# Gate phase of a decoder step: prompt columns in one matmul of 512, sample rows computed apart in fp32, and a finer order in two earlier stages

## The edit

Three things are done. First, in the gate phase `HT` becomes 512: only prompt columns. A step has two turns (m = 0, 1) of 12 matmuls of 512 columns, each filling one bank; banks are 0, 1 and 4, 5. Copies, sums and activations become one operation of 512 columns per m, and all semaphore counts follow. `TURNS` and the small `act_sample` cuts go.

Second, the 32 sample rows are computed apart from the raw weights: `sample_gates(p)` on PE (32 rows, fp32, four column groups, 16 matmuls of 256 columns in bank 2), `sample_copy` on ACT, `sample_turn(p)` on PE (4 fp32 matmuls with a constant that sums the four groups and turns the result, bank 6), `sample_sigmoid` on ACT and `sample_gated` on DVE. On PE, `sample_gates(p + 1)` stands between the steps PS4 and PS2 of pair p, and `sample_turn(p + 1)` between PS2 and PS3; for pairs 0 and 1 they stand among the 8 groups of pair 0. SP and POOL get a wait for `smp_full`, since the raw weights must have been read before they are overwritten.

Third, in the score stage the dense blocks 5, 6 and 7 are put one by one before scores `HALF + 8`, `+ 10`, `+ 12`; in the sample stage `hi_piece` and `sample_exp(0)` come later in ACT's list.

```diff
-        KEY_PARTS = {HALF + 6: (3, 5), HALF + 8: (5, KD)}
+        KEY_PARTS = {HALF + 6: (3, 5), HALF + 8: (5, 6), HALF + 10: (6, 7), HALF + 12: (7, KD)}
...
-        HT, HS = T // 2, NS // 2
+        HT = SEQ // 2
...
-                    pe.wait_ge(cross_done, sums_of(p) + n + 1)
+                    pe.wait_ge(cross_done, sums_of(p) + m + 1)
...
-                ps = psum_bank(n if j in (P11, P12, PS2) else 4 + n)[:, 0:CW[c]]
-                block_product(ps, seq_of(p, j, m) % NSLOT, comb[j], c, j in (P11, PS1, PS2, PS3))
+                ps = psum_bank(m if j in (P11, P12, PS2) else 4 + m)
+                block_product(ps, seq_of(p, j, m) % NSLOT, comb[j], j in (P11, PS1, PS2, PS3))
...
+            def sample_gates(p):
+                ...
+                for m in range(2):
+                    n = raw_of(p, m)
+                    pe.wait_ge(wr_landed[n], 16 * ((2 * p + m) // 4 + 1))
+                    for r in range(2):
+                        for g in range(4):
+                            ins = pe.matmul(s8_parts[32 * g:32 * g + NS, FU * m:FU * m + FU], h8[:, 4 * r + g, :],
+                                            wraw[n][:, 4 * r + g, :], start=r == 0, stop=r == 1, skip_group_check=True)
+                ins.then_inc(smp_full, 1)
+            def sample_turn(p):
+                pe.wait_ge(s8_act, 3 * p + 2)
+                pe.wait_ge(a8_done, p)
+                for m in range(2):
+                    for ds in range(2):
+                        at_ = (2 * m + ds) * NS
+                        ins = pe.matmul(s8_turned[:, at_:at_ + NS], s8_rows[m][:, P * ds:P * ds + P], k128["sum_q"],
+                                        start=True, stop=True)
+                ins.then_inc(smp_full, 1)
...
             for p in range(1, PAIRS):
                 for j in range(STEPS):
-                    for n in range(4):
-                        feed_block(p, j, n)
+                    for m in range(2):
+                        feed_block(p, j, m)
...
+                    if p + 1 < PAIRS and j == PS4:
+                        sample_gates(p + 1)
+                    if p + 1 < PAIRS and j == PS2:
+                        sample_turn(p + 1)
...
                     pair = 2 * g + j0 // 2
+                    if pair >= 1:
+                        next_piece(*sample_group(2 * pair - 1))
                     staged(*sample_group(2 * pair))
                     decay_logits(pair)
-                    if pair == 2:
-                        sample_exp(0)
                     if pair >= 1:
                         softplus(pair - 1)
-                    staged(*sample_group(2 * pair + 1))
+                    staged(*sample_group(2 * pair + 1), split=pair == GH - 1)
                 copy_out(mbS[g], bank("mb", g)[:, 0:NKS], "mb", g)
+                if g == 1:
+                    sample_exp(0)
...
-                for n in range(5):
-                    if n < 4:
-                        second_sum(p, n)
-                    if n >= 1:
-                        sum_12(p, n - 1)
+                for m in range(2):
+                    second_sum(p, m)
+                for m in range(2):
+                    sum_12(p, m)
```

More of the change, by code:

```diff
@@ L1705, in _ @@
                     h2_tile(NT - 1)
+                if g in (1, 4):
+                    sample_gates(g // 4)
+                if g in (2, 5):
+                    sample_turn(g // 5)
             for p in range(1, PAIRS):
                 for j in range(STEPS):
-                    for n in range(4):
-                        feed_block(p, j, n)
-                        if p == PAIRS - 1 and j == PS3 and n == 0:
-                            pe.wait_ge(sum_done, sums_of(PAIRS) - 4)
+                    for m in range(2):
+                        feed_block(p, j, m)
+                        if p == PAIRS - 1 and j == PS3 and m == 0:
                             sample_down(0)
+                    if p + 1 < PAIRS and j == PS4:
+                        sample_gates(p + 1)
+                    if p + 1 < PAIRS and j == PS2:
+                        sample_turn(p + 1)
             for q in range(len(KCS)):
@@ L2148, in weight_hi @@
                 if p > 0 and j in (PS1, PS2, PS3, P22):
-                    act.wait_ge(w_t_done, sums_of(p) + 2 * (PS1, PS3, PS2, P22).index(j) + m + 1)
+                    act.wait_ge(w_t_done, w_sums_of(p) + 2 * (PS1, PS3, PS2, P22).index(j) + m + 1)
                 ks, ds = block_of(j) if p > 0 else FIRST_W[j]
@@ new lines, in first_copy, with fifth_copy @@
+            def first_copy(p, m):
+                act.wait_ge(ff_full, ff_count(p, P11, m))
+                if p >= 2:
+                    act.wait_ge(cross_done, sums_of(p) - 1 + m)
+                act.activation(e1[m], psum_bank(m), ACT.Copy).then_inc(copy_done, 1)
+            def fifth_copy(p, m):
+                act.wait_ge(ff_full, ff_count(p, PS1, m))
+                act.wait_ge(a_done, a22_rows(p - 1))
+                act.activation(e5[m], psum_bank(4 + m), ACT.Copy).then_inc(copy_done, 1)
@@ new lines, in first_act, with second_sum, sum_12 @@
+                v.wait_ge(t_done, a_base(p) + 1)
+                v.tensor_tensor(act11, psum_bank(1), sg_a, ALU.mult).then_inc(a_done, 1)
+            def second_sum(p, m):
+                v.wait_ge(copy_done, sums_of(p) + m + 1)
+                v.wait_ge(ff_full, ff_count(p, PS2, m))
+                v.tensor_tensor(e1[m], psum_bank(m), e1[m], ALU.add).then_inc(sum_done, 1)
+            def sum_12(p, m):
+                v.wait_ge(sum_done, sums_of(p) + m + 1)
+                v.tensor_tensor(cx[m], psum_bank(4 + m), e1[m], ALU.add).then_inc(cross_done, 1)
@@ L3156, in _ @@
                     gated(p, 2, act22, e5[0], e5[1], sg_a)
-                for n in range(4):
-                    sum_21(p, n)
+                    sample_gated(p + 1)
+                for m in range(2):
+                    sum_21(p, m)
                 if not last:
```

334 lines of the change are left out of this document (157 added, 177 removed).

## The program it belongs to

```python
def _trunk_layer(x, ...):
    h = _rmsnorm(x, g_mix)
    ... = _project(h, w_in, ...)            # one wide input projection
    o_g = ...                               # gated linear attention
    o_d = dsa_fn(q_d, k_d, v_d, q_i, w_i, k_i, rel_bias)   # indexer scores, top-k, sparse attention
    x = x + (sigmoid(gate_g) * y_g + sigmoid(gate_d) * y_d) @ w_o
    hf = _rmsnorm(x, g_ffn)
    x = x + (silu(hf @ w_ffn_gate) * (hf @ w_ffn_up)) @ w_ffn_down     # D_FF = 2816
    return x, ...
xp = _trunk_layer(x_prompt, ...)            # 1024 rows
xs = _trunk_layer(x_sample, ...)            # 8 * 4 = 32 rows
```

## Where the time went without the edit

| what | value |
|---|---|
| median of 3 runs | 1898.52 us |
| profiled execution | 1899.55 us, span 1897.7 us |
| PE busy | 1862.9 us (98%) |
| PE weight loads | 1701.7 us (90%) |
| DVE busy | 1153.3 us (61%) |
| ACT busy | 717.0 us (38%) |
| POOL busy | 843.2 us (44%) |

### Profiler output for the unedited kernel

How to read it: one execution, slowest core, us unless ns; L and a number is a source line. 1 busy time by engine, 2 the same in 40 slices (tenths; PEclk the granted TensorE clock), 3 DMA queues, 4 the chain that set the end, 5 groups by cost and what they waited for, 6 DMA issues and landing times.

```text
span 1897.7 us, 33399 instructions
## 1 busy us (share of the span) xinstructions
PE 1862.9 (98%) x12841; PEld 1701.7 (90%) x12841; DVE 1153.3 (61%) x2313; ACT 717.0 (38%) x1309; POOL 843.2 (44%) x674
## 2 busy tenths in 40 slices
PE   6999999999999999999999999999999999999998
PEld 6689999998898888888889988999999999988887
DVE  5699999344555433466664522756666556475658
ACT  5443222323333356455553212443333333333335
POOL 3252222423322241111013220477888876798866
PEclk9999999999999999999999999999999999999999
DMA  5132332322222263355554341232233222465423
GB/s 176 29 98 82 120 112 80 102 80 79 80 66 71 74 190 103 144 195 184 191 196 152 113 158 49 95 130 84 90 107 127 96 84 84 173 236 177 139 67 125
DMA packets 167396, 224.77 MB, mean 118 GB/s; under 512 B 11272, under 2 KB 122670, under 8 KB 166478
## 3 DMA queue, kind: packets, MB, share of 16 engines
q1 hardware_dynamic: 161262, 203.88, 31.6%
q0 software_dynamic: 5984, 18.82, 2.9%
HBM read 152.87 MB, written 67.34 MB: 116 GB/s over the span
## 4 chain that ended last, share of the span: by engine, by line
PE 47%; DVE 1%; issue 1%; DMA 1%; ACT 0%; POOL 0%; SPq 0%; DVEq 0%; ACTq 0%
PE lgt L1656 5%; PE lgt L1653 5%; PE lgt L1655 4%; PE ring L1188 4%; PE ring L1190 4%; PE ring L1189 4%; PE ring L1656 3%; PE ring L1653 3%; PE ring L1655 3%; PE lgt L1691 2%; PE lgt L1693 2%; PE lgt L1695 2%; PE ring L1691 1%; PE ring L1693 1%; PE ring L1695 1%
## 5 line engine op out<-in xcount | busy, mean ns | idle before, releaser
L1188 PE MATMUL ring<-n_hi,piece_hi 128*128 128x352 f32 (+1 forms) x1304 | 432.8, 332 | 1.6 <-ACT arena L1745 0.9
L1190 PE MATMUL ring<-n_hi,piece_lo 128*128 128x352 f32 (+1 forms) x1304 | 421.0, 323 | 0.0
L1189 PE MATMUL ring<-n_lo,piece_hi 128*128 128x352 f32 (+1 forms) x1304 | 420.2, 322 | 0.0
L3274 POOL TENSOR_TENSOR piece_lo<-piece_whole,piece_hi 128x1024 fp32r<-128x1024 f32 (+2 forms) x48 | 105.8, 2205 | 502.0 <-ACT piece_hi L1758 501.9
L1745 ACT ACTIVATE arena<-ring 128x352 f32<-128x352 f32 (+6 forms) x358 | 147.4, 435 | 388.6 <-PE ring L1190 287.5
L3444 POOL TENSOR_TENSOR weight_lo<-weight_raw,weight_hi 128x512 fp32r<-128x512 f32 x152 | 224.8, 1497 | 111.0 <-ACT weight_hi L2151 109.9
L1188 PEld LDWEIGHTS ring<-n_hi,piece_hi 128*128 128x128 f32 (+1 forms) x1304 | 245.5, 188 | 9.1 <-issue 5.9
L1189 PEld LDWEIGHTS ring<-n_lo,piece_hi 128*128 128x128 f32 (+1 forms) x1304 | 246.2, 189 | 0.5
L1190 PEld LDWEIGHTS ring<-n_hi,piece_lo 128*128 128x128 f32 (+1 forms) x1304 | 245.2, 188 | 0.4
L2498 DVE TENSOR_SCALAR_CACHE_REDUCE arena<-arena 128x384 uint8<-128x384 f32 (+6 forms) x224 | 190.6, 874 | 1.4 <-DVE arena L2498 0.2
L3471 POOL TENSOR_TENSOR down_lo<-down_raw,down_hi 128x512 fp32r<-128x512 f32 x79 | 129.7, 1672 | 42.1 <-ACT down_hi L2247 42.0
(11 more groups left out here) (408 smaller groups left out, 4778.5 us busy)
## 6 DMA issues: line engine op xcount, KB each, us to landing
piece_whole<-w_in SPq DMA_DIRECT2D x54, 512.0 KB, 3.6
projected_rows<-arena SPq DMA_DIRECT2D x44, 528.0 KB, 2.7
rows_raw<-ffn_rows SPq DMA_DIRECT2D x21, 768.0 KB, 5.0
arena<-projected_rows SPq DMA_DIRECT2D x12, 1056.0 KB, 6.0
weight_raw<-w_ffn_gate SPq DMA_DIRECT2D x11, 1024.0 KB, 5.3
weight_raw<-w_ffn_up SPq DMA_DIRECT2D x11, 1024.0 KB, 7.5
down_raw<-w_ffn_down SPq DMA_DIRECT2D x3, 3072.0 KB, 10.4
arena<-projected_rows SPq DMA_DIRECT2D x16, 528.0 KB, 3.6
```

The source lines that it names most:

```text
L1188: pe.matmul(out, lhi, rhi, start=first, stop=False)
L1189: pe.matmul(out, lhi, rlo, start=False, stop=False)
L1190: return pe.matmul(out, llo, rhi, start=False, stop=last)
L3274: ins = g.tensor_tensor(lo, raw, hi, ALU.subtract)
```

## A guess before measuring

PE's instruction stream was taken as the path. Gate phase -29.6 + 21.5 + 2.0 + 17.5 + 1.5 = +12.9, earlier stages -2.9: +10.0 us, so 1908.5 us; 8-in-10 range 1897 to 1920.

## Measured

Change in run time: +0.52%.

The changed kernel takes 1908.69 us, the median of 6 runs (1906.42 to 1910.29), against 1898.72 of the kernel before on the same chip (6 runs, 1896.41 to 1900.66). The ratio is 1.0052, 95% interval 1.0042 to 1.0063: slower by 10.0 us, where 1908.5 us were forecast. The profiled execution took 1906.59 us, its span is 1904.9.

A forecast was written before the change was run, and what follows sets the result against it.

The forecast's parts named there:

- Matmuls of 512 columns: Gate phase: matmuls pace like the down projection's, 0.2269 us each, so a step takes 5.45 us; 29.6 us saved.
- B: Gate matmuls pace like the output projection's, 0.2323 us, so the saving falls by 10.1: 1918.5 us; chance 0.12.
- E: All 1872 prompt matmuls fall to the 2.4 GHz level, 0.2133 us, 25.5 us less: 1883 us; chance 0.08.
- rival F: Gaps in the gate phase pull the granted clock down for 3.4 us per pair: 1925 us; chance 0.03.
- The sample rows: Gate phase, PE's stream: sample_gates costs 1.95 us per pair, 21.5 for 11 pairs; sample_turn 1.0 us, 2.0 for pairs 0 and 1.
- The wait before PS3: Gate phase: PE waits at PS3 for DVE's sum_12, queued behind both second_sum; 1.75 us per pair, 17.5 in ten pairs.
- Nothing late at P12 and PS4: Gate phase: ACT's copies reach P12 and PS4 in time, with 1.9 and 1.4 us left; cost nothing.
- rival C: POOL's block sums end later, ACT's copy for PS4 comes 0.6 us late in ten pairs: +6, 1914.5 us; chance 0.10.
- The start of the phase: Gate phase start: PE waits 0.8 us at the first turn, ACT is about 0.7 later in pair 1; 1.5 us cost.
- The score stage: Dense parts one at a time remove most of DVE's 1.74 us standstill: 1.5 us gained (0 to 2).
- The sample stage: ACT's new order removes PE's waits of 0.51 and 0.87 us: 1.4 gained; nothing removes the 1.2 GHz stretch there.
- rival D: No measurable change: early stages give -7, both waits and clock stretches gone, or only the turn precedes PS3; 1900 to 1904, chance 0.20.

The follow-up runs named there:

- experiment 1: The kernel after with DVE's list alternating, each second_sum followed by its own sum_12: 1896.69 us, ratio 0.9997 to the kernel before.
- (2): The kernel before with all four second_sum of a pair put ahead of the four sum_12 on DVE: 1912.31 us, ratio 1.0069.
- experiment 3: The kernel after with half of sample_gates, 8 in place of 16 matmuls per pair: 1898.11 us, ratio 0.9994 to the kernel before.
- the gate part alone: The kernel after with the change's third part (score and sample stage) undone: 1909.72 us, ratio 1.0056 to the kernel before.
- ACT's order alone: The kernel before with only hi_piece and sample_exp(0) later in ACT's list in the sample stage: 1895.32 us, ratio 0.9984.
- experiment 4: The kernel after with alternating DVE sums and sample_turn of pairs 2 to 10 moved next to the following sample_gates: 1900.55 us, ratio 1.0011 to the kernel before.

## Afterwards

### Why the prediction was right

**PE's stream is the path: held.** What an edit took from it or put into it came back in the gate phase's length: -9.4 us where -9.8 were expected (experiment 1), +12.9 where +12.5 were (2), -8.2 where -10.2 were (3, where the distances say -9.5).

**Matmuls of 512 columns, 0.2269: held** (0.2267). The saving is 78 x (5.83 - 24 x 0.2267) = 30.4 us, 29.6 forecast. Rivals B and E fall with it, and rival F with the granted clock of 1.00 in the pair's window. The Trainium skill's rule ("TensorE: Matmul & The Clock Gate", "Wait — 56ns, not 53.3ns?") would have 215.8 ns; the trace, with 226.7, doesn't agree in this phase either.

**The sample rows, 1.95 forecast: 2.07 measured.** 11 x 2.07 = 22.7 in place of 21.5. The forecast took two thirds of `sample_down`'s 2.92 us, as if all of it grew with the number of records. The traces have 1.21 us for 16 records (experiment 3), 2.07 for 32 and 2.92 for 48: 0.86 for each 16, and 0.35 that are paid at every stop. In these 0.35 are 0.1 on the way out of the stream (0.32 from start to start, 1358.69 to 1359.01) and 0.1 on the way back; the earlier trace rows have the way out as well, 1652.73 where the prediction reckoned with 1652.64. The turn was 0.90 where it stood open, in place of 1.0.

**The wait before PS3, 1.75 forecast: 1.79 measured,** 17.9 us in ten pairs. Experiments 1 and 2 show its cause by taking it out and by putting it in elsewhere. The upper bound of 3.0 rested on PSUM sums slowed by POOL; they took 0.69 everywhere.

**Nothing late at P12 and PS4: held but for once.** P12 of pair 1 waits for ACT's copy, as shown above; the nine pairs behind it have no such wait, and rival C falls.

**The start of the phase, 1.5 forecast: 0.5.** Its first half, 0.8 us at the first turn, was wrong: ACT's two splits end at 1220.4 and the sample copies behind them at 1221.0, before PE's first turn at 1221.46; I had taken their place from the old list, where they ended at 1226.05. Its second half, 0.7 us because ACT is later in pair 1, is the wait at P12 there, 0.5. The terms as measured, -30.4 + 22.7 + 1.8 + 17.9 + 0.5 = +12.5, leave 0.1 of the 12.6.

**The score stage, 1.5 forecast: 0.35.** This is the step that was mis-sized most: I counted the pause in front of DVE's twelve operations as lost, but the scores behind the spread blocks come later too, and half of what the pause lost went into the twelve.

**The sample stage, 1.4 forecast: 1.4 by the order, and more by the clock.** The stage took 82.45 to 82.52 us in the three profiles with the old order and two half-clock stretches, 80.80 with the old order and one (the gate part alone), 79.17 to 79.43 in the four with the new order and one, and 77.74 to 77.75 in the three with the new order and none. The order gives 1.4: PE's waits for the key copies, 0.5 and 0.9 us, are in all four profiles with the old order and in none of the seven with the new. A stretch costs 1.6 to 1.7 by the differences of these lengths, and 1.4 in experiment 3, whose 79.17 us have it at 730 us instead of 702. "Nothing in the change removes it" was wrong: in every pair of like profiles, the new order has one stretch less. That would explain why ACT's order alone gives 3.0 us (1.3 to 4.7) and not 1.4; only the profiled execution of each kernel shows its stretches. The first half of rival D, both waits and their clock stretches gone, thus came true in the profiled execution, though not its total.

**The sum.** +10.0 forecast, +10.0 between the medians, but that it fits so well is luck. Between the two profiled executions the difference is 7.0: that of the kernel after, which has no stretch at half clock in the sample stage, lies 2.1 us below its own median, and that of the kernel before, with two, 0.8 above. In the terms, 1.15 us too much gain in the score stage stand against 1.0 too much cost at the start, 0.8 too little saved by the long matmuls against 1.2 too little paid for the sample rows, and the gain by the clock stretches wasn't in the sum at all. Neither forecast nor tested were the -0.7 us behind the gate phase and the +0.5 ahead of it. Behind it, PE's wait of 1.65 us for `x_low` is gone in the kernel after, and one of 0.6 for POOL's `down_lo` stands there. Ahead of it the kernel before is the odd one: its 449.03 us are the shortest of the eleven profiles (449.37 to 450.19 in the others), and the four experiments on the kernel before, with the same instructions there, took 449.6 to 449.7, so this is a difference between executions.

### What to carry to other kernels

When operations are merged into fewer and larger ones, write down again which instruction stands in front of each that another engine waits for: "the sum stands behind the next part" was harmless with four turns and cost 18 us with two, and making each sum right behind its own part gave half of it back (the other half is the turn that the wait had covered). Price every stop of a dense matmul stream on both sides, going out and coming back. And before moving work off a spot, ask who used it as cover: the late turn took away the time that DVE needed for the next sum.

### What the runs showed of the hardware that was not expected

**A multiplication on DVE can take twice as long beside POOL, a sum from PSUM doesn't.** The same `gate_b` multiplication, both inputs in SBUF, took 0.69 us in the kernel after, ahead of POOL's next work, and 1.52 in experiment 1, beside it. DVE after, POOL after, then DVE and POOL of experiment 1:

```profile
1368.70 0.69 DVE L3082 TENSOR_TENSOR gate_b<-cross,gate_b 128x512 f32<-128x512 f32 x1
```

```profile
1369.26 2.99 POOL L3477 TENSOR_TENSOR weight_lo<-weight_raw,weight_hi 128x512 fp32r<-128x512 f32 x2 [8.16 <-ACT weight_hi L2201]
```

```profile
1369.59 1.52 DVE L3082 TENSOR_TENSOR gate_b<-cross,gate_b 128x512 f32<-128x512 f32 x1
```

```profile
1368.03 2.53 POOL L3476 TENSOR_TENSOR weight_lo<-weight_raw,weight_hi 128x512 fp32r<-128x512 f32 x2 [5.57 <-ACT weight_hi L2201]
1370.51 3.45 POOL L3486 TENSOR_TENSOR weight_raw<-weight_raw 128x512 f32<-128x512 f32 x2
```

The sums with one input in PSUM took 0.68 to 0.69 in either case. The Trainium skill states it ("GPSIMD Engine Reference", "1. Specifications"): POOL shares its SBUF interfaces with DVE, and they contend for instructions with two SBUF inputs. The trace agrees. In experiment 4 the two multiplications took 1.53 and 1.60 us, 1.7 more than at 0.69 each, and P22 was late by 0.41; so DVE would have been in time without this, though no run tested it by itself.

The extra time is not in proportion to the work. In the kernel before, DVE:

```profile
1367.97 1.08 DVE L3041 TENSOR_TENSOR act_sample<-cross,gate_b 128x16 f32<-128x16 f32 x1
1368.97 0.68 DVE L3043 TENSOR_TENSOR act_b<-cross,gate_b 128x512 f32<-128x512 f32 x1
```

A multiplication of 16 columns took 1.08 us, and the one of 512 behind it 0.68, both while POOL worked on two `weight_lo` (1367.72 to 1370.80). So a multiplication beside POOL isn't always slow; which instruction waits for which was not tested.

**A half-clock stretch near the start goes with one less in the sample stage.** The gate part alone has the old order and a stretch at 18 to 25 us; its windows beside those of the kernel before, above:

```profile
18.00:25.00 7.00, 4.14 (x19) 3.67 (x17) 6.93 (x11) 5.86 (x15) 6.53 (x7) 0.52 1.08 336
702.00:706.00 4.00, 4.00 (x31) 4.00 (x30) 2.44 (x9) 2.06 (x4) 1.07 (x2) 1.00 0.99 354
732.00:736.00 4.00, 4.00 (x18) 4.00 (x17) 2.21 (x9) 2.31 (x5) 0.00 (x0) 0.62 0.01 2
```

Of eleven profiles four have the early stretch. With the old order of ACT's list there are two late ones without it (three profiles) and one with it (one); with the new order one without it (four) and none with it (three). The early one shows no cost: up to the score stage the four profiles with it took 64.6 to 65.7 us, the seven without it 65.8 to 66.7. A late one costs 1.4 to 1.7 us. That an execution falls one way or the other would explain a spread of 2 to 3 us between runs of one kernel, but only profiled executions show it, and no run was made to force it: this stays open.
